# RG-LRU stage walked by half token blocks: tanh gates in two table runs, the next half's convolution between, casts on ScalarE

### What does this kernel compute?

```python
y = u @ w_in + b_in                              # (S, 2048)
gate_branch, xb = split(y, 2)
gate_branch = gelu(gate_branch, approximate=True)
xb = causal_depthwise_conv(xb, conv_w, conv_b)   # 4 taps
g = sigmoid(einsum('bsnc,ncg->bsng', xb in 4 blocks of 256, gate_w) + gate_b)
gate_x, gate_a = g[..., :256], g[..., 256:]
log_a = 8 * gate_a * log_sigmoid(lam)
a = exp(log_a)
b = sqrt(-expm1(2 * log_a)) * (gate_x * xb)
h_t = a_t * h_{t-1} + b_t                        # scan along the sequence
out = (h * gate_branch) @ w_out + b_out
```

### Which lines change?

An item becomes half a token block: 8 halves of four chunks. The sigmoids become tanh of half the argument (`th`), with the half and the one folded into what follows (`u` is (1 + tanh) times the convolved input, in place; a is exp(k + k tanh); the root is of (1 - a^2)/4). In a half, the tanh and gelu steps come first and all exp, ln steps after. ScalarE also adds the bias of the projection (`xe`) and casts (`ca`). Six convolution buffers are rotated (`XCR`), and the next half's chunks are convolved (`cv`) between the steps of this half. The products of the scan go to four gelu buffers. The output projection (`om`, `oe`) of a block is spread over the half behind it. The first half's projections are issued in the last pass of the FFN before, and the next FFN's first weights and two first up steps ahead of the last output projection.

```diff
...
+                elif tb == 1:
+                    yield "n1", 1, 0, 7
+                    yield ("setup",)
+                elif tb == 2:
+                    yield "n1", 1, 1, 7
+                    yield "xm", 0, 0
+                    yield "xm", 0, 1
...
+    for c in range(4):
+        yield "xe", 0, c
+        yield "cv", 0, c
+        if c < 2:
+            yield "xm", 0, c + 2
+        yield "ca", 0, c
+        if c == 1:
+            yield "gt", 0, 0
+            yield "gt", 0, 1
+            yield "gb", 0, 0, 6
+            yield "gb", 0, 1, 7
+    yield "n2", 1, 1
+    yield "xm", 1, 0
+    yield "xm", 1, 1
+    for i in range(NHALF):
+        j = i + 1
+        more = j < NHALF
+        tb = i // 2 - 1
+        out = i % 2 == 0 and i > 0
+        for c in range(2):
+            yield "th", i, c
+            yield "u", i, c
+        if more:
+            yield "xe", j, 0
+            yield "cv", j, 0
+        yield "ge", i, 0, 6
+        if i % 2:
+            yield "gb", i, 1, 7
+        yield "gt", i, 2
+        yield "gt", i, 3
+        if more:
+            yield "xm", j, 2
+        yield "ge", i, 1, 7
+        yield "gb", i, 2, 6
+        if out:
+            yield "om", tb, 0, 7
+        for c in range(2, 4):
+            yield "th", i, c
+            yield "u", i, c
+        if more:
+            yield "xe", j, 1
+            yield "cv", j, 1
+            yield "xm", j, 3
+        yield "ge", i, 2, 6
+        last = 7 if i % 2 else 6
+        yield "gb", i, 3, last
+        yield "ge", i, 3, last
+        if out:
+            yield "oe", tb, 0, 7
+            yield "om", tb, 1, 7
+            yield "om", tb, 2, 6
+        if i in (1, 3):
+            yield "n2", 1, 2 + i // 2
+        elif i in (5, 7):
+            yield "n2", 2, i // 2 - 2
+        yield "ex", i, 0
+        yield "lm", i, 0
+        if more:
+            yield "xe", j, 2
+            yield "ca", j, 0
+            yield "ca", j, 1
+            yield "gt", j, 0
+            yield "gt", j, 1
+        if out:
+            yield "oe", tb, 1, 7
+            yield "om", tb, 3, 7
+        yield "sc", i, 0
+        if out:
+            yield "oe", tb, 2, 6
+            yield "om", tb, 4, 6
+        yield "sc", i, 1
+        if out:
+            yield "oe", tb, 3, 7
+            yield "om", tb, 5, 7
+        if more:
+            yield "cv", j, 2
+        if out:
+            yield "oe", tb, 4, 6
+            yield "om", tb, 6, 6
+            yield "oe", tb, 5, 7
+            yield "om", tb, 7, 7
+        if more:
+            yield "ca", j, 2
+        yield "hg", i, 0
+        yield "hg", i, 1
+        yield "ex", i, 1
+        yield "lm", i, 1
         if i == 0:
+            yield "n1", 1, 2, 7
+        elif i == 1:
+            yield "n1", 1, 3, 7
+        elif i % 2:
+            yield "n1", 2, i // 2 - 1, 7
+        if more:
+            yield "xe", j, 3
+        if j + 1 < NHALF:
+            yield "xm", j + 1, 0
+            yield "xm", j + 1, 1
+        yield "sc", i, 2
+        if out:
+            yield "oe", tb, 6, 6
+        yield "sc", i, 3
+        if out:
+            yield "oe", tb, 7, 7
+        if more:
+            yield "cv", j, 3
+            yield "ca", j, 3
+        yield "hg", i, 2
+        yield "hg", i, 3
+        if more:
+            yield "gb", j, 0, 6
+            if i % 2:
+                yield "gb", j, 1, 7
+        if i == 6:
+            for m in FGROUPS[0]:
+                yield "win", 1, m
+    yield "up", 1, 0, 0
+    yield "up", 1, 1, 0
     for mo in range(KD):
+        yield "om", 3, mo, 6 + mo % 2
+        yield "oe", 3, mo, 6 + mo % 2
...
+        XB = view(R2, 75776, F32, (NB + 4,))
+        XCR = [view(R2, o, F32, (NB,)) for o in (69632, 71680, 73728, 16384, 65536, 67584)]
+        XCB = [view(R2, o, BF16, (NB,)) for o in (0, 4096)]
...
+                elif what == "xe":
+                    _, i, c = st
+                    q.wait_ge(x_ps, (i, c))
+                    if (i, c) != (0, 0):
+                        q.wait_ge(conved, chunk_before(i, c))
+                        q.wait_ge(hist_out, chunk_before(i, c))
+                    act(XB[:, 3:3 + NB], PS(c % 2), AF.Identity, bias=cv("rg_b_in", 8 + 4 * (i % 2) + c)).then_inc(*x_sb.up((i, c)))
+                elif what == "ca":
+                    _, i, c = st
+                    q.wait_ge(conved, (i, c))
+                    if (i, c) == (0, 0):
+                        q.wait_ge(down, (0, len(FGROUPS) - 1, KD - 1, 1))
+                    elif (i, c) > (0, 1):
+                        q.wait_ge(gates_ps, (i, 1) if c >= 2 else (i - 1, 3))
+                    act(XCB[c % 2], XCR[(4 * i + c) % 6], AF.Copy).then_inc(*casted.up((i, c)))
+                elif what == "th":
+                    _, i, c = st
+                    n, jj = 2 * (i % 2) + c // 2, c % 2
+                    q.wait_ge(gates_ps, (i, c))
+                    if i == 0:
+                        q.wait_ge(setup, 0)
+                        q.wait_ge(down, final_down(0, NTB - 1))
+                    act(PS(2 + 2 * jj), PS(2 + 2 * jj), AF.Tanh, bias=dv("hgb", n * 4 + jj), scale=0.5).then_inc(*acts.up(("x", i, c)))
+                    if i:
+                        q.wait_ge(hg_done, (i - 1, c))
+                    act(AB[c], PS(3 + 2 * jj), AF.Tanh, bias=dv("hgb", n * 4 + 2 + jj), scale=0.5).then_inc(*acts.up(("r", i, c)))
+                elif what == "ge":
+                    _, i, c, bank = st
+                    q.wait_ge(gate_ps, (i, c))
+                    if i:
+                        q.wait_ge(hg_done, (i - 1, c))
+                    act(GL[c], PS(bank), AF.Gelu_apprx_tanh, bias=cv("rg_b_in", 4 * (i % 2) + c)).then_inc(*gelued.up((i, c)))
+                elif what == "ex":
+                    _, i, pr = st
+                    for c in (2 * pr, 2 * pr + 1):
+                        k = dv("c8h", 4 * (i % 2) + c)
+                        q.wait_ge(acts, ("r", i, c))
+                        act(AB[c], AB[c], AF.Exp, bias=k, scale=k).then_inc(*acts.up(("a", i, c)))
+                    for c in (2 * pr, 2 * pr + 1):
+                        q.wait_ge(acts, ("a", i, c))
+                        if (i, pr) != (0, 0):
+                            q.wait_ge(inp, (i, c - 2) if pr else (i - 1, c + 2))
+                        act(QB[c % 2], AB[c], AF.Square).then_inc(*acts.up(("a2", i, c)))
+                elif what == "lm":
+                    _, i, pr = st
+                    for c in (2 * pr, 2 * pr + 1):
+                        q.wait_ge(acts, ("a2", i, c))
+                        act(QB[c % 2], QB[c % 2], AF.Ln, bias=0.25, scale=-0.25).then_inc(*acts.up(("l", i, c)))
+                    for c in (2 * pr, 2 * pr + 1):
+                        q.wait_ge(acts, ("l", i, c))
+                        act(QB[c % 2], QB[c % 2], AF.Exp, scale=0.5).then_inc(*acts.up(("m", i, c)))
...
+                elif what == "cv":
+                    _, i, c = st
+                    ch = 4 * (i % 2) + c
+                    at = 4 * i + c
+                    xc = XCR[at % 6]
+                    if at == 3:
+                        q.wait_ge(down, (0, 2, KD - 1, NTB - 1))
+                    if at == 4:
+                        q.wait_ge(mixed, (0, NFF - 1, NTB - 1))
+                    if at >= 6:
+                        q.wait_ge(scanned, divmod(at - 6, 4))
+                    q.wait_ge(hist_in, (i, c))
+                    q.wait_ge(x_sb, (i, c))
+                    tensor_scalar(xc, XB[:, 0:NB], cv("rg_conv_w", ch), cv("rg_conv_b", ch), ALU.mult, ALU.add).then_inc(*conved.up((i, c, 0)))
+                    for kk in range(1, 4):
+                        q.wait_ge(conved, (i, c, kk - 1))
+                        stt(xc, XB[:, kk:kk + NB], cv("rg_conv_w", kk * 8 + ch), xc, ALU.mult, ALU.add).then_inc(*conved.up((i, c, kk) if kk < 3 else (i, c)))
+                elif what == "u":
+                    _, i, c = st
+                    xc = XCR[(4 * i + c) % 6]
+                    q.wait_ge(acts, ("x", i, c))
+                    stt(xc, PS(2 + 2 * (c % 2)), 1.0, xc, ALU.add, ALU.mult).then_inc(*opened.up((i, c)))
+                elif what == "sc":
+                    _, i, c = st
+                    xc = XCR[(4 * i + c) % 6]
+                    q.wait_ge(acts, ("m", i, c))
+                    q.wait_ge(opened, (i, c))
+                    tensor_tensor(xc, QB[c % 2], xc, ALU.mult).then_inc(*inp.up((i, c)))
+                    if i >= 2:
+                        q.wait_ge(state, (i - 2, c))
+                    q.wait_ge(inp, (i, c))
+                    q.go(e.tensor_tensor_scan(AB[c], AB[c], xc, dv("hst", 4 * (i % 2) + c), ALU.mult, ALU.add)).then_inc(*scanned.up((i, c)))
+                elif what == "oe":
+                    _, tb, mo, bank = st
                     q.wait_ge(down, ("r", tb, mo))
+                    stt(HT0[:, mo, ts(tb)], PS(bank), cv("rg_b_out", mo), HT0[:, mo, ts(tb)], ALU.add, ALU.add).then_inc(*added.up(("r", tb, mo)))
...
```

(189 more changed lines are left out.)

45 lines of the change are left out of this document (7 added, 38 removed).

### What did one profiled run look like?

The page is one execution under the profiler, slowest core; times in us unless marked ns, Lnnn a source line. Parts: engine busy times, 40 slices in busy tenths (PEclk is TensorE's granted clock), DMA queues, the critical chain, the costliest instruction groups (busy, mean ns, idle before and its releaser), DMA issues.

```text
span 3062.2 us, 34316 instructions; the slowest of 8 cores (3055.6 to 3062.2 us)
## 1 busy us (share of the span) xinstructions
PE 2720.7 (89%) x13792; PEld 1215.2 (40%) x13792; DVE 1402.7 (46%) x2358; ACT 984.0 (32%) x1870; POOL 342.9 (11%) x580
## 2 busy tenths in 40 slices
PE   5899999676759999998899999688887889999996
PEld 1344443222224444443344444345554544444442
DVE  2523344865654233435532345565555544432346
ACT  3111012767762100123011113156665773101113
POOL 0110010121121000100100000022211310101000
PEclk9999999888879999999999999899998899999998
DMA  7442370100034333600443224311102510434212
GB/s 155 45 52 21 35 103 1 28 1 0 1 29 53 37 35 35 69 1 14 51 46 41 22 28 131 78 30 27 34 20 71 129 24 1 52 45 48 27 16 110
DMA packets 230878, 133.62 MB, mean 44 GB/s; under 512 B 187840, under 2 KB 197312, under 8 KB 230592
## 3 DMA queue, kind: packets, MB, share of 16 engines
q0 software_dynamic: 200192, 82.85, 24.1%
q1 hardware_dynamic: 30528, 48.59, 5.0%
HBM read 189.08 MB, written 16.78 MB: 67 GB/s over the span
## 4 chain that ended last, share of the span: by engine, by line
PE 72%; DVE 12%; ACT 7%; DMA 3%; issue 2%; POOL 2%; SPq 1%; DVEq 0%; ACTq 0%; POOLq 0%
PE ps L587 72%; ACT R L752 6%; DVE R L904 6%; DVE R L907 3%; DMA R<-ffn_w_in 2%; DVE R L900 1%; SPq L1247 1%; POOL R L1189 1%; DVE R L1014 1%; DMA R<-diff_w_o 1%; ACT L752 1%; DVE EC L1110 0%; POOL EC L1184 0%; DVE R L1084 0%; DMA R<-R 0%
## 5 line engine op out<-in xcount | busy, mean ns | idle before, releaser
L587 PE MATMUL ps<-R 128*128 128x512 bf16 (+3 forms) x13440 | 2635.1, 357 | 277.0 <-ACT R L752 123.1
L587 PEld LDWEIGHTS ps<-R 128*128 128x128 bf16 (+1 forms) x13440 | 1186.6, 99 | 1712.8 <-issue 276.7
L752 ACT ACTIVATE R<-ps 128x512 bf16<-128x512 f32 (+6 forms) x1148 | 569.5, 545 | 1772.8 <-PE ps L587 1735.0
L907 DVE TENSOR_TENSOR R<-R,ps 128x512 bf16<-128x512 f32 x352 | 241.7, 687 | 993.1 <-ACT R L752 993.1
L904 DVE SCALAR_TENSOR_TENSOR R<-ps,R 128x512 f32<-128x512 f32 x640 | 440.6, 691 | 198.1 <-PE ps L587 198.1
L752 ACT ACTIVATE R<-R 128x512 bf16<-128x512 f32 (+1 forms) x444 | 244.4, 624 | 182.5 <-PE ps L587 135.7
L904 DVE SCALAR_TENSOR_TENSOR R<-R,EC 128x512 bf16<-128x512 f32 (+2 forms) x480 | 281.9, 643 | 29.4 <-ACT R L752 22.6
L1142 POOL DMA_DIRECT2D R<-ffn_w_in x88 | 110.2, 1276 | 1418.9 <-PE ps L587 1412.8
L907 DVE TENSOR_TENSOR R<-ps,R 128x512 f32<-128x512 f32 x160 | 103.5, 684 | 143.7 <-PE ps L587 143.3
L1207 POOL TENSOR_TENSOR R<-R,EC 128x128 bf16<-128x128 bf16 x256 | 104.5, 424 | 433.3 <-ACT R L752 430.4
L587 PE MATMUL ps<-R,EC 128*128 128x512 bf16 x224 | 82.6, 418 | 45.6 <-ACT R L752 31.7
(11 more groups left out here) (29 smaller groups left out, 215.2 us busy)
## 6 DMA issues: line engine op xcount, KB each, us to landing
R<-ffn_w_in POOLq DMA_DIRECT2D x88, 512.0 KB, 7.2
R<-ffn_w_out POOLq DMA_DIRECT2D x88, 256.0 KB, 11.3
h_spill<-R SPq DMA_DIRECT2D x4, 2048.0 KB, 8.6
R<-R SPq DMA_DIRECT2D x256, 32.0 KB, 1.9
R<-h_spill SPq DMA_DIRECT2D x4, 2048.0 KB, 20.7
outT<-R SPq DMA_DIRECT2D x4, 2048.0 KB, 7.2
R<-xT SPq DMA_DIRECT2D x3, 2048.0 KB, 31.4
R<-rg_w_in POOLq DMA_DIRECT2D x2, 2048.0 KB, 26.1
```

Of the source, the lines that this page charges most:

```text
L587: return q.go(e.matmul(out, lhsT, rhs, start=first, stop=final, skip_group_check=shared))
L752: return q.go(e.activation(out, in_, func, bias=bias, scale=scale))
L907: return q.go(e.tensor_tensor(out, in0, in1, op))
```

### What were the times without the change?

| what | value |
|---|---|
| time, median of 3 runs | 3066.67 us (3062.62 to 3317.47) |
| the profiled execution | 3063.68 us, span 3062.2 us |
| busy in the span: PE, DVE, ACT, POOL | 2720.7, 1402.7, 984.0, 342.9 us |
| 560 to 900 us: PE busy, granted clock | 47 to 87% of a stretch of 20 or 40 us, 0.67 to 0.91 |
| 0 to 560 us and 1000 to 1560 us: granted clock | 0.98 |
| ScalarE table loads, whole span | 51, mean 1283 ns |
| one scan, one product on GpSimd (128 x 512) | 1268 ns, 1266 ns |

### What was predicted before the run?

A ring through ScalarE, VectorE and GpSimd, not TensorE, sets the end; the change removes GpSimd. Halves take 314 us against 336, the start saves about 10, the end about 4: 36 us less, 3030 us, between 2988 and 3064.

### Did it help?

Slower: a run takes 0.82% more time than it did.

| | before | after |
|---|---|---|
| median of the runs | 3068.19 us | 3091.5 us |
| profiled execution | 3063.68 us, span 3062.2 us | 3090.63 us, span 3089.1 us |
| ratio after / before, 95% interval | | 1.0082 [1.0059, 1.0105] |

The change makes the kernel 0.8% slower, some 25 us; 36 us less was forecast.

A forecast was written before the change was run, and what follows sets the result against it.

The forecast's parts named there:

- the sum: Steady half: ScalarE's 27.4 us plus 10 of gaps, about 37.5, plus some 3 for additions and norms: 40.5 us against 42.
- a ring through ScalarE, VectorE and GpSimd: Before the change: ScalarE's 16 operations, VectorE's decay and scans, two GpSimd products, then the next run: 18.2 us.
- ScalarE's own work of 27.4 us a half: On ScalarE, each half: 36 operations of about 0.69 us and two table loads of 1.28 us.
- two casts that wait some 10 us: Third and fourth casts stand behind two scans and a convolution on VectorE; ScalarE covers about 2 us, leaving 10.
- 3 us for norms and output additions: Each half: output additions and norms, in order on the same engines, add some 3 us.
- The last half: The final half block, with nothing to convolve, takes 30 us, after seven halves of 40.5 us.
- the strongest way to slower: Late TensorE projection and gate groups delay gelu and casts, 13 us every half, about 3130 us; slower by over 2%: 0.07.
- The convolutions begun under the last FFN pass: At the start: beginning the convolutions under the preceding FFN's last pass saves about 10 us.
- A last projection of 16 us remains: At the end: the last output projection, 16.3 us of TensorE, stays.
- the next FFN's first steps ahead of it: At the end: up steps put ahead of the last projection save about 4 us.
- 22 shorter: All halves together: seven of 40.5 us and a last of 30 us make 314 us against 336.
- the 336 us: Kernel before: all 16 items, output projections and norms included, take about 336 us, 42 per half block.

### Why was the prediction wrong?

The change came out 0.8% slower (ratio 1.0082, interval 1.0059 to 1.0105; 3091.5 us), where 3030 us was forecast, between 2988 and 3064. **The main cause is that a half block took 47.6 us where the sum had 40.5: ScalarE waited 6.0 us a half for TensorE, which the sum had at nothing, and 14.8 us ahead of its casts, where the sum had 10, in part because GpSimd's products now slowed VectorE. On top of this the start came 12.7 us later instead of 10 us earlier.** With the products and the projections issued later and the start put back, the kernel took 3029.56 us. That this is the time forecast for the change itself is partly luck, as the end of this section shows.

What ScalarE waited for in the seven halves that have a next one, core 0 (us in total, times, longest us), in the change, 565.58 to 898.60 us:

```profile
ACT R L854 <- DVE R L1013: 103.8, 14, 10.2
ACT R L854 <- PE ps L694: 39.6, 17, 4.5
ACT ps L854 <- PE ps L694: 2.2, 2, 1.8
```

and with the products and the projections later and the start put back, 560.37 to 842.00 us:

```profile
ACT R L854 <- DVE R L1013: 81.2, 14, 8.7
ACT R L854 <- PE ps L694: 13.9, 11, 2.0
```

The rows with DVE are the waits ahead of the third and fourth cast of a half; the rows with PE are mostly (36.7 of 41.8 us in the change) waits ahead of the last gelus of a half.

Point by point:

- *What bounds the kernel before: a ring through ScalarE, VectorE and GpSimd, not TensorE, and the change takes GpSimd out of it.* Right in the main for the kernel before, and for GpSimd: its share of the chain of waits between 560 and 930 us fell from 12% to 0. But the new ring runs through TensorE as well: its share there rose from 24% to 34%.
- *ScalarE's own work of 27.4 us a half, two casts that wait some 10 us behind scans and convolutions, 3 us for norms and output additions, nothing for TensorE: 40.5 us.* This is the step that failed. A half measured 47.6 us: ScalarE busy for 26.7 us with the norms, 14.8 us of waits ahead of the two casts, 6.0 us of waits for TensorE. So the casts' wait was 4.8 us too short, TensorE's was missing, and the work was 3.7 us under the 30.4 set for it. Without the two costs below and with the old start a half took 40.2 us (26.6, 11.6 and 2.0 us): there the sum comes out, though its terms do so only nearly. Issuing the third cast behind the exp and ln steps takes 25 us off the stage and 27 us off these waits, so the third cast's wait was truly on the ring. The last half, with nothing to convolve, was right: 30 us forecast, 29.9 us measured to its last product.
- *Left out, first: a freed engine's work collides.* Before, the GpSimd products ran while VectorE stood idle (core 4: two products of 2.49 us together from 788.2 us, VectorE idle from 788.0 to 792.1). In the change they run beside the next convolution or scan. A tap then takes 945 ns on average, not 751. Moving the products behind the convolution brought taps to 752 ns and shortened the stage by 25 us (364.8 to 339.7). The Trainium skill has this on the page "SBUF — State Buffer", section "Who interferes with whom": a VectorE instruction with two SBUF inputs contends with a GpSimd instruction that reads SBUF. The trace agrees for the taps (three in 4.23 us beside two products, 2.33 us without).
- *Left out, second: TensorE's order.* The forecast named it as the strongest way to slower, at 13 us a half in two places, and gave little chance (0.07) to slower by over 2%; the sum itself had none of it. It was there, in one place: the next half's two projection groups stand ahead of the gate groups of this half's last gelus, and the chain of one half holds 11.7 us of TensorE ahead of the last gelu. Issuing them behind shortened the stage by 30 us (364.8 to 334.4), 4.3 us for each of seven halves. The mechanism was named, its size was a third of the price set, and the sum should have carried it.
- *The convolutions begun under the last FFN pass save about 10 us.* Wrong in sign: the first table load of the stage came 12.7 us later. In VectorE's order the convolutions stand behind all additions of that pass; nothing of them ran under it. The moved steps held the pass itself up: VectorE waited 5.1 us for the constants (at the same place before, 3.0 us for TensorE) and later 6.6 us for TensorE, which had the second block's norm and the first two projections to do ahead of the pass's last groups; a moved norm also stood ahead of the first `u`. Putting the start back took some 7 us off, 4.2 of them ahead of that load. The other 8.5 us fit four chunks being convolved ahead of the first tanh where there were two ahead of the first gelu, which was read from the trace and not tried.
- *A last projection of 16 us remains, and the next FFN's first steps ahead of it save about 4 us.* This was not tested alone. From the end of the last product to a table load of a later stage that both kernels have it takes 476.2 us before and 470.0 us in the change (core 0), so some 6 us were saved.

By the forecast's own terms (core 0), the start came out 22.7 us worse (12.7 later, not 10 earlier), the way from the first table load to the last product 39 us worse (17 us longer, 345.8 to 362.9, not 22 shorter), and the end 2 us better: some 60 of the 61 us between the forecast and the measured time. The seven halves alone lie 50 us above the sum; 10 of these do not show, because the 336 us that the forecast took for all items of the kernel before were 10 us under the measured 345.8.

By the edits, the products were worth 25 us, the projections 30 and the start 7, each alone, 62 together; taken out together they moved the ratio from 1.0082 to 0.9893, some 58 us. That this lands on 3030 us took errors of opposite sign: the start was still 8.5 us later than before and not 10 earlier, and from the first table load to the last product 35.6 us were saved, not 22.

Each of the two costs in the halves alone is as large as the whole slowdown, so no single one of them is "the" reason that the kernel is slower; either taken out alone shortens the stage by 25 us or more. With the products, the third cast and the projections all moved, the stage was 79 us shorter and the kernel's ratio to before 0.986, interval 0.976 to 0.996.

### What carries over to other kernels?

When a change takes one engine out of a ring, draw the new ring through every in-order queue, TensorE's too: a step waits for all that is issued ahead of it there, needed or not. Ask where the freed engine's work will run now, and beside what: here products that had cost nothing to VectorE began to slow its taps, worth 25 us. "Issued earlier" is not "runs earlier" when the step still stands behind the old work in its engine's list, and it can hold that work up, as the moved start did here.

### What did the runs show of the hardware?

VectorE operations with two SBUF operands and GpSimd products slow each other. In the change, core 0, the multiplication ahead of a scan and the scan itself, and GpSimd's two products beside them:

```profile
695.53 1.42 DVE L1016 TENSOR_TENSOR R<-R 128x512 f32<-128x512 f32 x1 [3.51 <-ACT R L854]
696.98 2.18 DVE L1117 TENSOR_TENSOR_SCAN R<-R,EC 128x512 f32<-128x512 f32 x1
...
700.43 1.28 DVE L1117 TENSOR_TENSOR_SCAN R<-R,EC 128x512 f32<-128x512 f32 x1
```

```profile
695.12 2.95 POOL L1292 TENSOR_TENSOR R<-R 128x512 bf16<-128x512 f32 x2 [10.69 <-PE ps L694]
```

The scan beside the products takes 2.18 us, the next one, clear of them, 1.28; the multiplication 1.42 against 0.69 elsewhere. Both engines pay, VectorE most: the two products take 2.95 us, against 2.49 with the products later. An operation with only one tile operand in SBUF can pay too: the first operation of a convolution took 1.19 us beside a product (702.27, 797.91 and 893.48 us, core 0) and 0.52 to 0.56 elsewhere. Why was not tried.

Three separate costs on one in-order ring added up almost exactly (25.1 + 25.2 + 30.4 us alone, 79.4 us together).
